# Attention products of two pairs of iterations issued together, every second step

**Profiler page.** How to read it: one execution, slowest core, us unless ns; L and a number is a source line. 1 busy time by engine, 2 the same in 40 slices (tenths; PEclk the granted TensorE clock), 3 DMA queues, 4 the chain that set the end, 5 groups by cost and what they waited for, 6 DMA issues and landing times.

```text
span 1463.7 us, 24797 instructions; the slowest of 8 cores (1459.8 to 1463.7 us)
## 1 busy us (share of the span) xinstructions
PE 1257.5 (86%) x8207; PEld 485.9 (33%) x8207; DVE 684.8 (47%) x930; ACT 970.3 (66%) x1246; POOL 330.4 (23%) x333
## 2 busy tenths in 40 slices
PE   2799998656276778999998999999799999899995
PEld 1355553212021222333332333333233333344442
DVE  1578773798952323423227342332823412464226
ACT  4444556887998997776667777667778876343214
POOL 1455441212002204100225400122440001140014
PEclk9899999868599999999999999999999999999998
DMA  8624469999600060332221242422143242245441
GB/s 193 128 37 65 73 73 108 108 116 112 89 2 1 1 202 30 99 111 88 95 108 59 73 137 92 169 87 87 58 109 102 87 145 87 99 140 200 144 144 58
DMA packets 45192, 143.32 MB, mean 98 GB/s; under 512 B 13456, under 2 KB 22800, under 8 KB 34192
## 3 DMA queue, kind: packets, MB, share of 16 engines
q1 hardware_dynamic: 32480, 110.29, 22.5%
q0 software_dynamic: 12592, 31.46, 17.6%
HBM read 164.81 MB, written 29.36 MB: 133 GB/s over the span
## 4 chain that ended last, share of the span: by engine, by line
PE 69%; ACT 12%; DVE 8%; issue 7%; DMA 2%; POOL 2%; DVEq 0%; ACTq 0%; SPq 0%; POOLq 0%
PE ps L639 68%; ACT PT L954 6%; ACT lr L954 2%; DVE H L1257 1%; ACT L961 1%; ACT la L954 1%; DMA xT<-xT 1%; DVE dn L1484 1%; DMA tabS<-ropeS 1%; DVE HF L1436 1%; DVE gz L1257 1%; POOL ylq L453 1%; DVE y L1251 1%; POOL sqn L453 0%; POOL sumb L581 0%
## 5 line engine op out<-in xcount | busy, mean ns | idle before, releaser
L954 ACT ACTIVATE PT<-ps,misc 128x1024 bf16<-128x1024 f32 x512 | 536.8, 1123 | 106.8 <-PE ps L639 106.4
L639 PE MATMUL ps<-AT,ring 128*128 128x512 bf16 x1024 | 234.9, 382 | 0.0
L639 PE MATMUL ps<-QT,KT 64*128 64x512 bf16 x1024 | 173.7, 394 | 65.5 <-ACT PT L954 59.8
L639 PE MATMUL ps<-hb,ring 128*128 128x512 bf16 x960 | 224.3, 380 | 1.9 <-DVE gz L1251 1.0
L639 PE MATMUL ps<-PT,VX 128*32 128x512 bf16 x3072 | 219.9, 393 | 0.0
L1251 DVE TENSOR_TENSOR AT<-rl 128x512 bf16<-128x512 f32 x128 | 88.8, 695 | 201.0 <-ACT rl L954 200.3
L1251 DVE TENSOR_TENSOR gz<-ps,rr 128x512 f32<-128x512 f32 x64 | 44.2, 691 | 250.6 <-PE ps L639 248.0
L639 PEld LDWEIGHTS ps<-AT,ring 128*128 128x128 bf16 x1024 | 95.1, 98 | 134.9 <-issue 31.2
L954 ACT ACTIVATE rl<-ps 128x512 f32<-128x512 f32 x128 | 76.5, 597 | 91.3 <-PE ps L639 83.6
L639 PEld LDWEIGHTS ps<-hb,ring 128*128 128x128 bf16 x960 | 87.2, 98 | 130.2 <-issue 37.5
L453 POOL TENSOR_TENSOR ysq<-y 128x512 bf16<-128x512 f32 x16 | 19.2, 1200 | 437.8 <-DVE y L1251 437.8
(11 more groups left out here) (133 smaller groups left out, 1470.9 us busy)
## 6 DMA issues: line engine op xcount, KB each, us to landing
ring<-wbf SPq DMA_DIRECT2D x80, 1024.0 KB, 4.8
wbf<-wst POOLq DMA_DIRECT2D x20, 1024.0 KB, 103.1
H<-xT SPq DMA_DIRECT2D x4, 2048.0 KB, 12.4
xT<-xT POOLq DMA_DIRECT2D x7, 1024.0 KB, 9.5
out<-H SPq DMA_DIRECT2D x24, 256.0 KB, 7.7
wsq<-w_in SPq DMA_DIRECT2D x8, 384.0 KB, 8.8
wsf<-w_in SPq DMA_DIRECT2D x8, 256.0 KB, 9.2
wsg<-w_in SPq DMA_DIRECT2D x8, 256.0 KB, 8.6
```

Of the source, the lines that this page charges most:

```text
L639: return e.matmul(out, lhsT=lhsT, rhs=rhs, start=start, stop=stop)
L954: return e.activation(out=out, in_=in_, func=func, **kw)
```

**Timings so far.**

| | before |
|---|---|
| time, median of 3 runs | 1483.62 us (1466.15 to 1637.62) |
| the profiled execution: its time, and its span | 1465.27 us, 1463.7 us |
| busy: TensorE, ScalarE, VectorE, GpSimd | 1257.5, 970.3, 684.8, 330.4 us |
| exponentials (PT<-ps), 512 | 536.8 us busy |
| score matmuls (ps<-QT,KT), 1024 | 173.7 us busy |
| products (ps<-PT,VX), 3072 | 219.9 us busy |
| stretch 400 to 560 us: TensorE, ScalarE busy | 116.35, 147.80 us of 160 |
| stretch 560 to 837 us: TensorE, ScalarE busy | 263.82, 196.25 us of 277 |
| stretch 837 to 1088 us: TensorE, ScalarE busy | 237.69, 177.08 us of 251 |
| stretch 1088 to 1260 us: TensorE, ScalarE busy | 171.88, 129.19 us of 172 |

**Computes.**

```python
def block_attention(q, k, v):                      # 8 query heads, 2 key/value heads, head dim 64
    ...
    def attend(q_blk):
        sc = jnp.einsum('bqhgd,bkhd->bhgqk', q_blk, k, preferred_element_type=jnp.float32) * scale
        pr = jax.nn.softmax(sc, axis=-1)
        return jnp.einsum('bhgqk,bkhd->bqhgd', pr.astype(v.dtype), v)
...
    y_attn = block_attention(q, k, v)
    ...
    y_lru = hr * jax.nn.gelu(xg)
    y = jnp.concatenate([rms_norm(y_attn, attn_out_norm[l]), rms_norm(y_lru, lru_out_norm[l])], axis=-1)
    h = h + y @ w_out[l]
    m = rms_norm(h, mlp_norm[l]) @ w_up[l]
    h = h + jnp.square(jax.nn.relu(m)) @ w_down[l]
    gate = jax.nn.sigmoid((rms_norm(h, ple_norm[l]) @ w_ple_gate[l]).astype(jnp.float32)).astype(h.dtype)
    h = h + gate * (p[l] @ w_ple_proj[l])
return rms_norm(h, final_norm)
```

**Patch.** Products are issued at odd steps only, for four iterations: those of the step before and of this one. First come the 16 products with values, then the 8 with ones; two iterations share each half of bank 5's denominators as before. Even steps have scores and units alone. The PT buffers go from four to six. The two denominator buffers become one, and VectorE waits for the products with the reciprocals of the group before (`s_y0`) before it writes it. At the end of a group the products no longer go behind the units, and ScalarE's copy comes behind both exponentials of the step, not between them.

```diff
     PT = [K.take(f"PT{i}", 1024, BF16) for i in range(4)]
-    dn = [K.take(f"dn{i}", 512, F32) for i in range(2)]
+    dn = K.take("dn", 512, F32)
+    PT.append(K.take("PT4", 1024, BF16))
...
+    PT.append(G.take("PT5", 1024, BF16))
...
                 u, kt = n // 32, n % 32
-                for k in range(2):
+                for k in range(4):
                     e.wait_ge(s_exp, n + k + 1)
...
                     for h in range(4):
                         vo = ((kt + k) % 4) * 192 + 128 * (h // 2) + 32 * (h % 2)
                         mm(PS(4, 0, [[1, 512]], p0=32 * h, np_=32), VX[kt // 4].c(vo, vo + 32),
-                           PT[(n + k) % 4].c(512 * (h // 2), 512 * (h // 2) + 512), kt + k == 0, kt + k == 31)
+                           PT[(n + k) % 6].c(512 * (h // 2), 512 * (h // 2) + 512), kt + k == 0, kt + k == 31)
...
-                for k in range(2):
+                for k in range(4):
                     for h2 in range(2):
-                        i_ = mm(PS(5, 0, [[1, 512]], p0=64 * k + 32 * h2, np_=32), VX[0].c(64, 96),
-                                PT[(n + k) % 4].c(512 * h2, 512 * h2 + 512), kt == 0, kt == 30)
+                        i_ = mm(PS(5, 0, [[1, 512]], p0=64 * (k % 2) + 32 * h2, np_=32), VX[0].c(64, 96),
+                                PT[(n + k) % 6].c(512 * h2, 512 * h2 + 512), kt + k // 2 == 0, kt + k // 2 == 29)
                 i_.then_inc(s_pv, 1)
...
-                if m % 16:
-                    pv(2 * m)
+                if m % 2:
+                    pv(2 * m - 2)
                 for u in SLOTS[m]:
                     if u[0] in todo:
                         todo[u[0]](*u[1:])
-                if m % 16 == 0:
-                    pv(2 * m)
...
-                if n >= 4:
-                    e.wait_ge(s_pv, n // 2 - 1)
+                if n >= 6:
+                    e.wait_ge(s_pv, (n - 6) // 4 + 1)
...
             def sums_out(u):
-                e.wait_ge(s_pv, 16 * u + 16)
+                e.wait_ge(s_pv, 8 * u + 8)
...
                 if m < PAIRS:
                     exp(2 * m)
+                if m < PAIRS:
+                    exp(2 * m + 1)
                 if m and m % 16 == 0:
                     sums_out(m // 16 - 1)
-                if m < PAIRS:
-                    exp(2 * m + 1)
...
-                e.wait_ge(s_pv, 16 * u + 16)
+                e.wait_ge(s_pv, 8 * u + 8)
+                if u:
+                    e.wait_ge(s_y0, u)
```

More of the change, by code:

```diff
@@ L1136, in exp @@
                     e.wait_ge(s_scan, 20)
-                if n >= 4:
-                    e.wait_ge(s_pv, n // 2 - 1)
+                if n >= 6:
+                    e.wait_ge(s_pv, (n - 6) // 4 + 1)
                 table("tanh", "ln")
-                act(PT[n % 4].full(), PS(2 * (n % 2), 0, [[1, 1024]]), AF.Exp, scale=SCALE,
+                act(PT[n % 6].full(), PS(2 * (n % 2), 0, [[1, 1024]]), AF.Exp, scale=SCALE,
                     bias=misc.c(M_NB, M_NB + 1)).then_inc(s_exp, 1)
             def sums_out(u):
-                e.wait_ge(s_pv, 16 * u + 16)
+                e.wait_ge(s_pv, 8 * u + 8)
                 if u >= 4:
@@ L1472, in sums_out @@
             def sums_out(u):
-                e.wait_ge(s_pv, 16 * u + 16)
-                e.tensor_copy(out=dn[u % 2].c(0, 512, p0=64, np_=64), in_=PS(5, 0, [[1, 512]], p0=64, np_=64)).then_inc(s_ud, 1)
+                e.wait_ge(s_pv, 8 * u + 8)
+                if u:
+                    e.wait_ge(s_y0, u)
+                e.tensor_copy(out=dn.c(0, 512, p0=64, np_=64), in_=PS(5, 0, [[1, 512]], p0=64, np_=64)).then_inc(s_ud, 1)
                 e.wait_ge(s_ud, 2 * u + 1)
-                tt(dn[u % 2].c(0, 512, np_=64), PS(5, 0, [[1, 512]], np_=64), dn[u % 2].c(0, 512, p0=64, np_=64), ALU.add).then_inc(s_ud, 1)
+                tt(dn.c(0, 512, np_=64), PS(5, 0, [[1, 512]], np_=64), dn.c(0, 512, p0=64, np_=64), ALU.add).then_inc(s_ud, 1)
             def recip(u, k):
@@ L1482, in recip @@
                     e.wait_ge(s_ud, 2 * u + 2)
-                d_ = dn[u % 2]
+                d_ = dn
                 q.on(e.reciprocal(out=d_.c(k * 128, (k + 1) * 128, np_=64), in_=d_.c(k * 128, (k + 1) * 128, np_=64)))
```

**Effect.** Change in run time: +2.8%.

| | before | with the change |
|---|---|---|
| first comparison: median, lowest to highest | 1497.36 us, 1465.04 to 1637.62 | 1514.67 us, 1505.43 to 1526.54 |
| ratio | | 1.0275, 95% interval 1.0204 to 1.0346 |
| second comparison: median, lowest to highest | 1466.12 us, 1464.81 to 1536.21 | 1505.64 us, 1505.09 to 1506.43 |
| ratio | | 1.0270, 95% interval 1.0251 to 1.0288 |

The forecast was 1473 us, in a range up to 1489. The medians are of all executions, but the ratios leave out slow ones, above all those in which one half of the chip's cores ran over 1% longer than the other at a lower clock.

What follows compares the result with a forecast made beforehand. The prediction took ScalarE to bound the kernel from the first scores to about 560 us and TensorE from 560 to 1260 us. From 1465 us, -12 + 12 + 10 - 2 gave about 1473 us, range 1452 to 1489.

Steps and rivals of the forecast that it cites:

- Scores 0.3 us late in each of 33 pairs in the ScalarE-bound steps: ScalarE-bound stage: 24 products in place of 12 delay the next scores to about 524.6, wanted at 524.3; +10 us.
- Fewer changes of kind on TensorE: TensorE-bound stages, 94 pairs of steps: one block of products less in two steps, 0.12 us a block; -12 us.
- waits in even steps: TensorE-bound stages: even steps without products wait for exponentials, 0.3 or 0.1 us, 0.65 for four empty ones; +12 us.
- The copy of the sums behind both exponentials: At the borders of groups: the copy moves behind both exponentials and waits less; -2 us.
- Six PT buffers and one denominator buffer hold nothing up: Whole change: six buffers and one denominator buffer should never hold anything up; no time charged.
- The other side: Long odd steps: exponentials catch up there, even steps cost nothing, and the kernel ends at 1456 us; no separate chance given.

**Why the prediction was wrong.**

The forecast was 1473 us, 0.5% slower; the kernel takes 1505.6 us, 2.7% slower, in the second comparison, whose runs agree best (1466.1 us before).

**The main cause.** In steps 0 to 63 ScalarE's exponentials are the bound. Products of four iterations in one piece stand between one pair of scores and the next, the scores come so late that ScalarE waits 0.42 us in each pair of steps, and while ScalarE then works, TensorE is idle longer. With that idle time the granted clock fell: from 400 to 560 us its mean is 0.78 in place of 0.93. Where it is at its low level, 1.2 of 2.4 GHz, the 24 products take up to 2.75 us in place of 1.48 and ScalarE waits 1.65 to 2.1 us, so each engine waits longer for the other. With the change put into steps 0 to 63 alone the kernel took 1495.5 us against 1466.1.

**The two parts of it.** With twelve extra matmuls in TensorE's idle time in each even step to 62, and all else as changed, the clock stayed at 0.91 to 1.00 and the kernel took 1485.8 us, 12.2 us above the 1473.6 us of the kernel with the change from step 64 on alone. That is the lateness at nearly full clock. The whole change took 1505.6 us, 19.8 us more: the clock. (It ran beside another set of runs of the kernel before; with each taken against its own, the clock's part is 20.5 us.) With 16 products ahead of the scores in place of 24, and eight matmuls put into each even step, the lateness went from most pairs, the clock was 0.93, and the kernel took 1475.3 us. So products issued every second step are not enough to lower the clock. That the late scores alone lower it is argued and not shown, since that run also put matmuls into the even steps.

The idle time in the timelines is in line with that. TensorE's waits for ScalarE in a pair of steps were 2 x 0.54 us of 4.02 before, 1.14 + 0.61 us of 4.54 with the change at full clock, 0.38 + 0.61 us of 4.55 with the extra matmuls, and 0.32 + 0.16 + 0.61 us of 4.11 with 16 products ahead. Only the second went with a mean clock of 0.78; in these steady pairs it has both the largest sum and the longest single wait. Two readings keep this from being more than in line. Over all of 400 to 560 us TensorE was idle 47 us with the change and 46 before, since at the low clock the same work lasts longer. And single waits of 1.5 to 2.6 us occur there six times before, but only once, at 1.83 us, with the change; all its others are at most 1.26 us. What exactly the clock goes by is open; shown is that matmuls in the idle time brought it back.

The page "TensorE: Matmul & The Clock Gate" of the Trainium skill says, under "What's actually happening", that the low level is the default state and that activity releases it. The traces agree in the direction: more matmuls, even useless ones, brought the clock from 0.78 to between 0.91 and 1.00.

Point by point:

- *Scores 0.3 us late in each of 33 pairs in the ScalarE-bound steps, +10 us.* The mechanism was right. At full clock ScalarE waited 0.42 us a pair, the pair took 4.54 us in place of 4.02, and all of it came to 12 us. The forecast took ScalarE to want the scores at 524.3; by the row of its twelve exponentials it wants them at 524.1, so its own sum gives 0.5 us a pair and some 17 us. The step that failed is that this sum took the clock for unchanged. The trace before had a clock of 0.92 to 0.93 in that stretch, so it did fall at times there, with TensorE waiting for ScalarE in every step. A change that adds to those waits had to be charged for the clock. That was worth 20 of the 32.6 us between forecast and measurement; the next point is another 7.
- *Fewer changes of kind on TensorE, -12 us; waits in even steps, +12 us.* Each mechanism is in the rows: a pair whose even step has two units is 0.11 us shorter, one with a single up unit in each step 0.28 us longer. The balance was 6.8 us, not 0, with the change from step 64 on alone. The term that was too small is the wait: there are 58 even steps with one unit, not some 50, and the 55 pairs of them whose odd step has one or two units grew by 0.20 us on average. With the 0.12 us saved that is a wait of about 0.32 us each (an estimate from the two traces), where the forecast had 0.3 for half of them and 0.1 for the rest. The page "TensorEngine Tiling (Array Packing)" of the Trainium skill states under "Key Properties" that a change of tiling mode drains TensorE. The rows agree: from start to the next matmul's start 12 products take 0.77 us and 24 take 1.41, twelve times 0.053 us more, which leaves 0.13 us that a block costs beside its work.
- *The copy of the sums behind both exponentials, -2 us.* It brought nothing: the 16 copies waited 3.7 us in all before and 3.7 us with the change on core 0, and up to 6 us on other cores.
- *Six PT buffers and one denominator buffer hold nothing up.* Right within a microsecond: both are in the kernel that took 1473.6 us, and its steps 0 to 63 took 148.6 us against 147.7 before.
- *The other side, 1456 us by catching up in odd steps.* It did not come: in a one-unit even step the scores wait for the second exponential, and the whole pair ends longer by 0.28 us, so the odd step does not give it back.

**What to carry to other kernels.**

Where another engine is the bound, a longer piece of work on the idle engine costs as soon as it outlasts the slack of the next hand-over: compare that one distance (here 1.41 us of products against 1.41 - 0.42, about 1.0 us; a piece of 0.98 us left no gap), not the shares of busy time. If the idle engine is TensorE and its granted clock is already below 1 in that stretch, price the change at both levels of the clock: here added waits went with a lower clock, and the lower clock added waits. Where the engine that issues the pieces is the bound, joining two of them gained 0.13 us a pair as long as the step left without its piece stayed long enough for the other engine, and lost 0.20 us a pair where it did not.

**What the runs showed of the hardware.**

- Matmuls whose results nobody reads made the kernel 20 us faster: 1485.8 us against 1505.6, with twelve of them, 32 columns wide, in each of 32 even steps, all in idle time.
- The clock fell though TensorE had matmuls in every pair of steps, and from 400 to 560 us waited once for 1.83 us and otherwise for at most 1.26 us at a time. Waits of 1.14 + 0.61 us a pair went with a mean clock of 0.78 over 160 us, waits of 2 x 0.54 us with 0.93.
- The low clock takes turns with the full one within a few microseconds: products at 542.46 ran in 1.48 us, those at 547.00 in 2.49.
- Joining products into one block saves 0.13 us beside their work: 12 take 0.77 us to the next matmul, 24 take 1.41.
